# Layer 1's gating value tiles computed inside layer 0's output steps

### Which function is being tuned?

```python
def mixer_layer(x, c, pool_hist, gla_state, pos0, lp):
    shift, scale, gate = ada_modulation(c, ada_w, ada_b)
    h = rmsnorm(x, pre_g) * (1.0 + scale) + shift
    z = h @ w_in
    a, g_a, u, v_b, g_b, q, k, v_c, g_c, z_lr, g_m = split_cols(z)
    y_a, new_hist = pool_mixer(a, pool_hist, pos0, pool_w, pool_scale)   # trailing means
    y_a = y_a * jax.nn.silu(g_a)
    y_b, v_rows = sgu_mixer(u, v_b, sgu_g, sgu_w, sgu_b)   # u * (tril(W) LN(v) + b)
    y_b = y_b * jax.nn.silu(g_b)
    ...
    m = (gm[..., :D_MODEL] * (y_a @ w_oa)
         + gm[..., D_MODEL:2 * D_MODEL] * (y_b @ w_ob)
         + gm[..., 2 * D_MODEL:] * (y_c @ w_oc))
    out = m @ w_out
    x = x + gate * rmsnorm(out, post_g)
    return x, new_hist, new_state, v_rows

def layernorm(x, g):
    mu = jnp.mean(xf, axis=-1, keepdims=True)
    xc = xf - mu
    y = xc * lax.rsqrt(jnp.mean(xc * xc, axis=-1, keepdims=True) + EPS)
```

### Which lines change?

Layer 1's 17 value products and their statistics leave its stage B. Tile t is computed in step t+10 of layer 0's stage O, at the end of the step, and its normalised rows are kept in a part of `ycat` instead of `vnb`. Its variance goes into the same Ln and Exp as the two sums of squares; from step 17 on, and in layer 0's stage B, GpSimd forms the factors by a power. Transposes come one step later (tile n-5), the steps folded into stage A reach to step 28, and the modulation moves one step back. The weights `vb`, `a`, `ga` and `u` of layer 1 change places and load times. In layer 0's stage A the scans of the first four items come earlier, and a Silu is run once in the head.

```diff
-        MOD_AT = {8: 0, 12: 1, 16: 2, 20: 3, 21: 4}
+        VLAG = 10
+        def vst(l, t):
+            if l == 1 and t + VLAG + 1 < NTILE:
+                return stO[(t + VLAG + 1) % 6], 2, 3, 6, 9
+            return stB[t % 3], 6, 7, 8, 9
+        MOD_AT = {9: 0, 13: 1, 17: 2, 21: 3, 22: 4}
...
+        def pe_V(pe, l, t):
+            c0, R = TILES[t]
+            if t == 0:
+                pe.wait_ge(*at("w", l, "vb"))
+            if l == 1 and (t % 4 == 0):
+                pe.wait_ge(*at("P0.hT", 1, min(t + 3, 16)))
+            b = fill(pe, "main", ("B.v", l, t), ("B.vn", l, t) if t < 16 else ("B.vs", l))
+            mm8(pe, banks[b][0:R, :], lambda k: hT[:, k, c0:c0 + R], lambda k: W[l, "vb"][:, k, :]).then_inc(
+                *ev("pe_B", "B.full.v", l, t))
...
         def pe_Ostep(pe, l, n):
-            if l == 0 and 0 <= n - 4 < NTILE:
-                pe_tp(pe, n - 4)
+            if l == 0 and 0 <= n - 5 < NTILE:
+                pe_tp(pe, n - 5)
...
+            if l == 0 and 0 <= n - VLAG < NTILE:
+                pe_V(pe, 1, n - VLAG)
...
# ScalarE, a step
-            if has_o or has_x:
-                c = slice(2 if has_o else 3, 4 if has_x else 3)
-                d = slice(c.start + 2, c.stop + 2)
+            if (n < NTILE or l == 1) and (has_o or has_x):
+                has_v = l == 0 and n - VLAG - 1 >= 0
+                c = slice(3 if has_v else 4 if has_o else 5, 6 if has_x else 5)
+                d = slice(c.start + 3, c.stop + 3)
+                if has_v:
+                    act.wait_ge(*at("B.var", 1, n - VLAG - 1))
...
+            if l == 0 and 0 <= n - VLAG - 1 < NTILE:
+                act_vn(act, 1, n - VLAG - 1)
...
# VectorE, the end of a step
             if n == 1:
                 dve_idg(dve, l, 1)
+            if l == 0 and 0 <= n - VLAG < NTILE:
+                dve_vstat(dve, 1, n - VLAG)
...
+        def dve_vstat(dve, l, t):
+            R = TILES[t][1]
+            st, so, cm, cv = stB[t % 3], *vst(l, t)[0:3]
+            dve.wait_ge(*at("B.full.v", l, t))
+            if t >= 3:
+                dve.wait_ge(*at("B.vn", l, t - 3))
+            dve.bn_stats(out=st[0:R, 0:6], in_=banks[bank("B.v", l, t)][0:R, :]).then_inc(*ev("dve_B", "B.bn", l, t))
+            dve.wait_ge(*at("B.bn", l, t))
+            dve.bn_aggr(out=so[0:R, cm:cv + 1], in_=st[0:R, 0:6]).then_inc(*ev("dve_B", "B.var", l, t))
...
# VectorE, stage A
+        def a_steps(l):
+            for step in range(22):
+                if step >= 2:
+                    yield 2, step - 2
+                if step < 20:
+                    yield "x", step
+                    for i in {1: (1, 2, 3), 2: (), 3: ()}.get(step, (step,)) if l == 0 else (step,):
+                        yield 0, i
...
# GpSimd
+        def pool_pow(pool, out, ms, key):
+            pool.tensor_scalar(out=out, in0=ms, scalar1=EPS, scalar2=None, op0=ALU.add).then_inc(*ev("pool_O", "eps", *key))
+            pool.wait_ge(*at("eps", *key))
+            pool.tensor_tensor(out=out, in0=out, in1=mhalf[0:out.shape[0], :].broadcast_to(list(out.shape)),
+                               op=ALU.pow).then_inc(*ev("pool_O", *key))
+        def pool_Ostep(pool, l, n):
+            t, tx, tv = n - 1, n - 3, n - VLAG
+            st = stO[n % 6]
+            if l == 0 and NTILE <= n < NTILE + 3:
+                pool.wait_ge(*at("P0.sq", 1, tx))
+                if n == NTILE:
+                    pool.wait_ge(*at("O.ss", 0, t))
+                c = slice(4, 6) if n == NTILE else slice(5, 6)
+                pool_pow(pool, st[:, c.start + 3:c.stop + 3], st[:, c], ("O.rstd", 0, n))
+            if 0 <= t < NTILE:
+                R = TILES[t][1]
+                pool.wait_ge(*at("O.t", l, t, 1))
+                pool.wait_ge(*at("O.x", l, t))
+                pool.tensor_tensor(out=xo[t % NXO][0:R, :], in0=xo[t % NXO][0:R, :], in1=tO[t % 2][0:R, :],
+                                   op=ALU.add).then_inc(*ev("pool_O", "O.add", l, t))
+            if l == 0 and tv < NTILE and tv + VLAG + 1 >= NTILE:
+                R = TILES[tv][1]
+                pool.wait_ge(*at("B.var", 1, tv))
+                pool_pow(pool, stB[tv % 3][0:R, 8:9], stB[tv % 3][0:R, 7:8], ("B.rstd", 1, tv))
...
# stage B of layer 0, ScalarE and GpSimd
-                    act.wait_ge(*at("B.var", l, t))
-                    act.activation(out=st[0:R, 8:9], in_=st[0:R, 7:8], func=AF.Ln, bias=epsc[0:R, :]).then_inc(
-                        *ev("act_B", "B.ln", l, t))
-                    act.wait_ge(*at("B.ln", l, t))
-                    act.activation(out=st[0:R, 8:9], in_=st[0:R, 8:9], func=AF.Exp, scale=-0.5).then_inc(
-                        *ev("act_B", "B.rstd", l, t))
+                if l == 0:
+                    for t in range(NTILE):
+                        st = stB[t % 3][0:TILES[t][1], :]
+                        pool.wait_ge(*at("B.var", 0, t))
+                        pool_pow(pool, st[:, 8:9], st[:, 7:8], ("B.rstd", 0, t))
```

More of the change, by code:

```diff
@@ L296, in emit_program @@
         tM = [r([128, 512], F32) for _ in range(2)]
-        r = Region(arena, YC_O + 4 * NT * 2, MT_O)
         NXO = 9
-        xo = [r([128, 1024], F32) for _ in range(NXO)]
+        r = Region(arena, YC_O, YC_O + 4 * NT * 2)
+        xo = [r([128, 1024], F32) for _ in range(4)]
+        r = Region(arena, YC_O + 8 * NT * 2, MT_O)
+        xo += [r([128, 1024], F32) for _ in range(NXO - 4)]
         tO = [r([128, 1024], F32) for _ in range(2)]
@@ L305, in emit_program @@
         G_bc = [r([128, 1024], F32), None]
-        stO = [r([128, 8], F32) for _ in range(6)]
+        stO = [r([128, 12], F32) for _ in range(6)]
         junko = r([128, 512], BF16)
@@ L510, in pe_A @@
                 if s == 0:
-                    if l == 1 and it < 5:
+                    if l == 1 and it < 10:
                         pe_Ostep(pe, 0, NTILE + it)
@@ L556, in pe_A_y @@
                 ins.then_inc(*ev("pe_A", "A.full.o", l, bi))
-        def pe_B(pe, l):
[L559 to L565, removed]
+        def pe_V(pe, l, t):
[7 more added lines that the diff above has]
+                *ev("pe_B", "B.full.v", l, t))
+        def pe_B(pe, l):
+            wu, wg = W[l, "u"], W[l, "gb"]
+            for t in range(NTILE if l == 0 else 0):
+                pe_V(pe, l, t)
                 if t in (0, 1):
@@ L579, in pe_B @@
                     *ev("pe_B", "B.full.u", l, it))
+                if l == 1 and it == 0:
+                    pe_A_y(pe, l, 18)
                 if g == 0:
@@ L584, in pe_B @@
                     R = TILES[t][1]
-                    ins = pe.matmul(banks[b][:, i * 128:i * 128 + R], lhsT=vnb[0:R, t, gs], rhs=WT[0:R, g, 0:R],
+                    ins = pe.matmul(banks[b][:, i * 128:i * 128 + R], lhsT=vrows(t, g, g + 1)[:, 0, :], rhs=WT[0:R, g, 0:R],
                                     start=True, stop=True)
                 ins.then_inc(*ev("pe_B", "B.full.s", l, it))
+                if l == 1 and it == 0:
+                    pe_A_y(pe, l, 19)
                 b = fill(pe, "main", ("B.g", l, it), ("B.silu", l, it))
@@ L761, in act_x0_sq @@
                 act.wait_ge(*at("P0.sq", 0, XSEQ[XSEQ.index(t) - 1]))
+            if t == 8:
+                act.wait_ge(*at("P0.silu", 0))
             n = XSEQ.index(t)
@@ L796, in act_head @@
                 act_x0_rstd(act, 4 * h, 4 * h + 4)
+            act.wait_ge(*at("P0.sq", 0, 7))
+            act.activation(out=junk0[:, 0:1], in_=epsc, func=AF.Silu).then_inc(*ev("act_P0", "P0.silu", 0))
             act_x0_mod(act, 0, (0, 1))
@@ L820, in act_A @@
                 if s == 0:
-                    if l == 1 and it < 5:
+                    if l == 1 and it < 12:
                         act_Ostep(act, 0, NTILE + it)
@@ L841, in act_A, with act_vn @@
                         *ev("act_A", "A.orow", l, bi))
+        def act_vn(act, l, t):
+            R = TILES[t][1]
+            st, _, _, cr, cn = vst(l, t)
+            act.wait_ge(*at("B.nmr", l, t))
+            act.activation(out=vrows(t, 0, 4), in_=banks[bank("B.v", l, t)][0:R, :].rearrange("p (g c) -> p g c", c=128),
+                           func=AF.Identity, scale=st[0:R, cr:cr + 1], bias=st[0:R, cn:cn + 1]).then_inc(*ev("act_B", "B.vn", l, t))
         def act_B(act, l):
@@ L845, in act_B @@
             act.wait_ge(*at("A.y", l, 19))
[L846 to L851, removed]
-                    act.wait_ge(*at("B.var", l, t))
-                    act.activation(out=st[0:R, 8:9], in_=st[0:R, 7:8], func=AF.Ln, bias=epsc[0:R, :]).then_inc(
-                        *ev("act_B", "B.ln", l, t))
-                    act.wait_ge(*at("B.ln", l, t))
-                    act.activation(out=st[0:R, 8:9], in_=st[0:R, 8:9], func=AF.Exp, scale=-0.5).then_inc(
-                        *ev("act_B", "B.rstd", l, t))
[L858 to L862, removed]
+            if l == 0:
+                act.wait_ge(*at("P0.xn", 0, 15))
+                act.wait_ge(*at("P0.sq", 0, 15))
```

(116 more changed lines are left out.)

36 lines of the change are left out of this document (23 added, 13 removed).

### What does the profiler show before the change?

One profiled execution on the slowest core, in us unless ns is written; L12 is line 12 of the kernel. 1 busy time (PEld: TensorE's weight loads), 2 busy tenths in 40 slices (PEclk: granted clock), 3 DMA queues, 4 the chain that ended last, 5 costly groups with the idle time before them and its releaser, 6 DMA issues.

```text
span 1607.3 us, 28019 instructions; the slowest of 8 cores (1602.8 to 1607.3 us)
## 1 busy us (share of the span) xinstructions
PE 1480.2 (92%) x8722; PEld 728.6 (45%) x8722; DVE 867.0 (54%) x1597; ACT 636.7 (40%) x1487; POOL 358.3 (22%) x432
## 2 busy tenths in 40 slices
PE   1688999998999999999778999999989999999997
PEld 1244454555444444544333444445544444444443
DVE  1266666767434443444778747667763343434365
ACT  3363415666332222222655362366653222222244
POOL 2020013665110101010443001245531010100036
PEclk9799999999999999999999999999999999999999
DMA  9937405233844647153954032422285013403056
GB/s 186 200 57 103 56 1 76 41 49 65 128 51 69 80 66 92 27 80 65 242 199 86 1 53 37 60 37 48 50 133 71 2 24 43 58 9 53 1 205 228
DMA packets 160720, 125.93 MB, mean 78 GB/s; under 512 B 63508, under 2 KB 149092, under 8 KB 160576
## 3 DMA queue, kind: packets, MB, share of 16 engines
q0 software_dynamic: 85584, 61.71, 29.5%
q1 hardware_dynamic: 74992, 62.43, 14.0%
HBM read 152.92 MB, written 19.78 MB: 107 GB/s over the span
## 4 chain that ended last, share of the span: by engine, by line
PE 77%; DVE 9%; ACT 5%; issue 5%; DMA 3%; POOL 1%; DVEq 0%; ACTq 0%; POOLq 0%; SPq 0%
PE bank L352 71%; DMA arena<-ada_w 3%; DVE arena L1426 1%; PE bank L652 1%; DVE arena L1438 1%; DVE arena L1323 1%; PE bank L654 1%; PE bank L660 1%; DVE arena L1410 1%; DVE arena L1446 1%; ACT arena L916 1%; DVE arena L1459 1%; DMA arena<-arena 1%; DVE arena L1176 1%; ACT arena L913 1%
## 5 line engine op out<-in xcount | busy, mean ns | idle before, releaser
L352 PE MATMUL bank<-arena 128*128 128x512 bf16 (+3 forms) x7552 | 1378.3, 341 | 13.9 <-DMA arena<-ada_w 5.6
L352 PEld LDWEIGHTS bank<-arena 128*128 128x128 bf16 (+1 forms) x7552 | 632.0, 98 | 705.3 <-issue 33.1
L1392 DVE TENSOR_TENSOR arena<-bank,arena 128x512 f32<-128x512 f32 (+1 forms) x240 | 142.8, 598 | 319.5 <-PE bank L352 304.3
L970 ACT ACTIVATE arena<-bank 128x512 f32<-128x512 f32 (+1 forms) x240 | 125.3, 523 | 445.5 <-DVE arena L1399 218.1
L1656 POOL TENSOR_TENSOR arena<-arena 128x1024 f32<-128x1024 f32 (+1 forms) x34 | 85.4, 2512 | 156.8 <-DVE arena L1410 88.0
L1572 POOL TENSOR_SCALAR arena<-arena 128x256 bf16<-128x256 f32 x120 | 108.7, 922 | 38.5 <-DVE arena L1354 38.4
L1295 DVE TENSOR_TENSOR arena<-arena,bank 128x512 bf16<-128x512 bf16 (+1 forms) x80 | 46.0, 592 | 65.9 <-ACT bank L881 65.9
L1499 POOL DMA_DIRECT2D arena<-w_oa x8 | 6.1, 764 | 325.4 <-PE bank L352 317.6
L881 ACT ACTIVATE bank<-bank 128x512 f32<-128x512 f32 (+1 forms) x80 | 39.5, 509 | 72.3 <-PE bank L352 72.2
L1438 DVE SCALAR_TENSOR_TENSOR arena<-bank,arena 128x512 f32<-128x512 f32 (+1 forms) x68 | 47.9, 745 | 34.4 <-ACT arena L1017 34.4
L1514 POOL DMA_DIRECT2D arena<-w_in x22 | 19.7, 899 | 177.6 <-PE bank L352 135.0
(11 more groups left out here) (147 smaller groups left out, 1134.2 us busy)
## 6 DMA issues: line engine op xcount, KB each, us to landing
arena<-w_in POOLq DMA_DIRECT2D x22, 1024.0 KB, 15.7
arena<-xin SPq DMA_DIRECT2D x32, 512.0 KB, 10.9
arena<-ada_w POOLq DMA_DIRECT2D x12, 1024.0 KB, 22.6
arena<-w_in POOLq DMA_DIRECT2D x24, 512.0 KB, 15.7
x1s<-arena SPq DMA_DIRECT2D x16, 512.0 KB, 4.8
arena<-x1s SPq DMA_DIRECT2D x16, 512.0 KB, 6.1
y<-arena SPq DMA_DIRECT2D x16, 512.0 KB, 3.8
arena<-w_oc POOLq DMA_DIRECT2D x8, 512.0 KB, 9.2
```

Source lines behind the costliest of these rows:

```text
L352: ins = pe.matmul(out, lhsT=lhs(k), rhs=rhs(k), start=(k == 0), stop=(k == n - 1))
L970: act.activation(out=gsg[i][:, 0:Wd], in_=banks[bank("M.g", l, dm, bi, i)][:, 0:Wd], func=AF.Sigmoid).then_inc(*ev("act_M", "M.sig", l, dm ...
L1392: dve.tensor_tensor(out=t_, in0=p, in1=gsg[i][:, 0:Wd], op=ALU.mult).then_inc(*ev("dve_M", "M.mul", l, dm, bi, i))
```

### How long did it take before?

| | before |
|---|---|
| time, median of 3 runs | 1609.61 us |
| the profiled execution: time, span | 1608.82 us, 1607.3 us |
| TensorE (PE) busy | 1480.2 us, 92% |
| VectorE (DVE) busy | 867.0 us, 54% |
| ScalarE (ACT) busy | 636.7 us, 40% |
| GpSimd (POOL) busy | 358.3 us, 22% |
| chain that ended last, by engine | PE 77%, DVE 9%, ACT 5%, issue 5%, DMA 3%, POOL 1% |

### Did it help?

The kernel now needs 1.5% less time.

The changed kernel took 1585.22 us (median of 4 runs, 1583.89 to 1585.76) against 1608.43 us of the kernel before in the same job (1608.41 to 1609.61): a ratio of 0.985, 95% interval 0.9839 to 0.9862, or 23 to 24 us less. In some runs of each of these kernels cores of one or both dies were granted a lower clock and took longer; the times leave such runs out, a trace with such cores is read on its other cores, and a kernel that had no other run has no time here. The 8 cores span 1577.8 to 1584.2 us, before 1602.8 to 1607.3 us.

A forecast was written before the change was run, and what follows sets the result against it. With TensorE 92% busy, only its idle time could be won, the add-to-sum loop setting 5.20 us steps; gains of 8, 7, 4 and 5 us summed to 24 us, giving 1586 us, range 1572 to 1602.

The forecast's parts named there:

- The steps without a tile: Layer 0's output steps before the tenth: they keep their 5.20 us, as the later transposes do not break the loop.
- Steps 10 to 16: Layer 0's output steps with value tiles: TensorE becomes the limit at 5.8 us; 7 tiles bring 8 us.
- The ten tiles among the items of stage A: First items of layer 1's pooling branch: ten tiles fill TensorE's idle time, counted as 7 us because of VectorE's load.
- the term of 8 us: Gain from 7 tiles in steps 10 to 16: moving one in costs 0.6 us and saves 1.8 us.
- VectorE's load: Layer 1's pooling branch: VectorE, at 16.70 and 17.53 us of 20, gets about 1 us more a tile.
- The old value stage's idle time: Layer 1's old value stage: 2.78 us idle in 40 and some more at its border, together 4 us.
- Layer 0 was to bring 5 us: Layer 0's value stage without ScalarE's Ln, Exp and their table loads, and the early scans: 5 us together.
- The slower outcome: VectorE's wait for the value tile and GpSimd's powers stretch some 20 steps by 1.5 us past the gain: about 1615 us.

### Why was the prediction right, and where its terms were not?

The prediction gave 1586 us and the kernel took 1585.22 us. The main cause of the gain is the one forecast: 17 value tiles of layer 1, some 29 us of TensorE's time (17 x 1.73 us), were put where TensorE would in part have waited. With the tiles back in stage B and everything else as changed the kernel took 1599.77 us, 14.6 us more (12.7 us between the traces), of the 23 to 24 us in all. That the terms add up to 24 us is in part luck, since their misses cancel. By the medians over the cores:

- The steps without a tile were to keep 5.20 us, and did: 5.20 us after. The reason given was that VectorE's one-column sum is held until GpSimd's add has ended. That is shown: with the sum fed by one tensor and a scalar per partition it takes 0.20 us in the middle of an add, the step falls to 3.99 us and the kernel to 1569.78 us.
- Steps 10 to 16 were to be limited by TensorE at 5.8 us, for a gain of 8 us. The term brought about 10 us. From the first add to that of tile 16 the steps grew by only 2.0 us over the kernel with the tiles back (91.3 against 89.3 us), and seven tiles are 12.1 us of TensorE's time. Four of the six intervals between the adds of these steps took 5.3 us. The one with a modulation, which the prediction had not told apart, took in its tile for almost nothing (7.16 us, and 7.08 us with the tiles back). TensorE's own pace is 5.63 us from transposes to transposes, under the 5.8 us forecast, and in the longer steps it ran ahead, so that this pace did not set the short ones.
- The ten tiles among the items of stage A were to bring 7 us. This term was mis-sized most: it brought 2.9 us, the 13.0 us between the start of stage O and the start of stage C less the 10.1 us above. The idle time it was to fill was read off two windows of the kernel before, 4.96 us of the 20 from 840 us on and 3.62 of the next 20, but 3.75 of the 4.96 us lay ahead of step 17, in gaps of steps that the term of 8 us already used; the rows are below. Between the add of tile 16 and the end of stage A TensorE was idle for 9.6 us with the tiles back and for 6.7 us with them in place. What is left there is mostly behind the last tile, where nothing was put: 4.6 us of the 35 us from 900 us on. VectorE's load, which the prediction gave as the reason to count less than the idle time, isn't shown to be the limit: in that stretch VectorE's own idle time grew, from 16.0 of 71.9 us to 20.0 of 85.0 us.
- The old value stage's idle time was to bring 4 us by moving the tiles away. It brought 5.1 us, but not by the move: with the tiles in their old place and GpSimd's power for Ln and Exp, the stage took 118.0 instead of 123.1 us. With Ln and Exp a tile's statistics and factor took 1.94 us, longer than TensorE's 1.73 us for the tile, so that TensorE waited 2.78 us behind the last tile. About 1 us of the 5.1 us goes with a lower granted clock that all cores had there before.
- Layer 0 was to bring 5 us and brought 8.2 us by the start of its stage O. With the scans put back that stage started 5.0 us later (755.0 us), with Ln and Exp put back in layer 0's value stage 3.5 us later (753.5 us), and the sum of the two is close to the 8.2 us. By stages it is less clean: from the end of stage A to the start of stage C the kernel took 121.9 us before, 119.2 us with Ln and Exp put back and 117.8 us after, and before, the two cores that kept their full clock there took 121.0 us. The remaining 1.8 us were not taken apart.

TensorE in the kernel before, from the transposes (L498) and the product (L352) of step 16 to the transposes of step 17. Both waits, 1.14 and 2.61 us, lie in the window from 840 us, and the first of the ten tiles has its place only at the end of step 17:

```profile
844.06 0.61 PE L498 MATMUL bank<-arena 128*128 128x128 bf16 x8 [1.14 <-DVE arena L1446]
844.60 3.64 PE L352 MATMUL bank<-arena 128*64 128x512 bf16 x16
850.85 0.61 PE L498 MATMUL bank<-arena 128*128 128x128 bf16 x8 [2.61 <-DVE arena L1446]
```

The five sum up: 10.1 + 2.9 + 5.1 + 8.2 us, less 0.7 us by which stages O and A got longer without the tiles (167.2 to 167.9 us), less 1.2 us lost behind stage C's start, is the 24.4 us between the medians of the cores (1604.7 and 1580.3 us).

The slower outcome that the prediction named did not come about. VectorE's wait for a tile at the end of a step costs little, as the chain from there to the next use has two steps: with the transposes a step earlier, which tightens it, the kernel took 1585.85 us, 0.6 us more. GpSimd's two operations for a factor took 0.22 and 0.57 us where nothing held them and at most 1.20 and 1.52 us; VectorE waited for them four times, 4.8 us in all, and the list of TensorE's waits names neither of them. With Ln and Exp put back in layer 0 the whole kernel still took 1585.50 us, since its last stage was 2.0 us shorter.

### What carries over to other kernels?

Work of the busiest engine that waits on nothing new is well placed where that engine is idle in another engine's loop: there a 1.73 us tile cost the kernel 0.3 us on average; where TensorE had little idle time the same tile cost 1.4 us. Count each stretch of idle time for one term only, by the steps it lies in and not by a window over them. Before filling such a gap, look at what makes the loop: here the form of one tiny instruction was worth 15.4 us in the changed kernel, more than the whole moving of tiles. And a stage's idle time can have a cause inside it (here Ln and Exp for each tile) that goes away without moving anything: put one part back at a time to see which part it was.

### What did the hardware show that was not expected?

A VectorE instruction of one column, with two inputs in SBUF, takes 142 ns when GpSimd is idle and up to 2309 ns while GpSimd adds two tensors, and ends with that add; the same sum with one tensor input and a scalar per partition takes 195 to 215 ns in all 34 uses. The Trainium skill, "GPSIMD Engine Reference", section 1 (Specifications), says that GpSimd's SBUF interfaces are shared with VectorE and are contended by VectorE instructions with two SBUF inputs or in a two-port mode. For the two inputs the trace agrees: 2.30 us at 780.21 us, until 782.51 us, where the add has ended at 782.49 us.

In one place the trace shows a hold the other way too: GpSimd's one-column addition of epsilon, 0.22 us alone, took 1.02 us from 853.41 us in the kernel after and ended at 854.43 us, with a VectorE scan that ran until 854.41 us. And putting Ln and Exp back in layer 0 alone made the last stage 2.0 us shorter on all cores: its last sum no longer met an add. ScalarE's table loads took 1.28 us each in the traces, as the Trainium skill, "ScalarE: Activation LUTs", section "What ACT_TABLE_LOAD costs", has them (about 1283 ns). Eight of the 20 went.
